# Moving the 16x16 substitution ahead in the order of steps, splitting its transfers between two queues, and realigning the tiles

**Trace summary.** One profiled execution on the slowest core, in us unless ns is written; L12 is line 12 of the kernel. 1 busy time (PEld: TensorE's weight loads), 2 busy tenths in 40 slices (PEclk: granted clock), 3 DMA queues, 4 the chain that ended last, 5 costly groups with the idle time before them and its releaser, 6 DMA issues.

```text
span 911.1 us, 13462 instructions
## 1 busy us (share of the span) xinstructions
PE 894.8 (98%) x4595; PEld 718.6 (79%) x4595; DVE 555.2 (61%) x972; ACT 291.6 (32%) x594; POOL 72.4 (8%) x138
## 2 busy tenths in 40 slices
PE   9999998999999999999999999999999999999998
PEld 7887776687888888888888888888888777567877
DVE  7248467346877777776653344397787463875554
ACT  6234456523322222222210111253221113454710
POOL 0000000000110001000010000000000000000000
PEclk9999999999999999999999999999999999999999
DMA  8766543253766555566555655568555232221553
GB/s 273 243 193 190 160 139 116 89 158 128 234 198 198 195 184 188 196 200 198 185 185 192 193 195 198 169 217 256 185 151 168 87 94 93 93 82 59 182 190 137
DMA packets 53861, 154.73 MB, mean 170 GB/s; under 512 B 9628, under 2 KB 15020, under 8 KB 53688
## 3 DMA queue, kind: packets, MB, share of 16 engines
q1 hardware_dynamic: 22320, 75.70, 26.3%
q0 software_dynamic: 19008, 69.21, 23.3%
q10 hardware_dynamic: 12488, 9.19, 3.3%
HBM read 149.60 MB, written 4.49 MB: 169 GB/s over the span
## 4 chain that ended last, share of the span: by engine, by line
PE 87%; DVE 5%; issue 3%; ACT 2%; DMA 2%; DVEq 0%; SPq 0%; POOLq 0%; ACTq 0%
PE bank L672 75%; DMA HI<-wstream 1%; PE bank L731 1%; DVE LO L1643 1%; PE bank L1113 1%; PE bank L809 1%; PE bank L1093 1%; PE bank L833 1%; PE bank L823 1%; DMA RAW<-wstream 1%; PE bank L1104 1%; PE bank L1024 0%; DVE SQ L1625 0%; PE bank L1046 0%; ACT GH L1234 0%
## 5 line engine op out<-in xcount | busy, mean ns | idle before, releaser
L672 PE MATMUL bank<-GH,HI 128*128 128x512 f32 (+1 forms) x724 | 293.0, 405 | 1.5 <-issue 1.5
L672 PE MATMUL bank<-GH,LO 128*128 128x512 f32 (+1 forms) x724 | 281.9, 389 | 0.0
L672 PE MATMUL bank<-GL,HI 128*128 128x512 f32 (+1 forms) x724 | 281.3, 389 | 0.0
L1643 DVE TENSOR_TENSOR LO<-RAW,HI 128x1024 fp32r<-128x1024 f32 x88 | 107.5, 1222 | 118.2 <-DMA HI<-wstream 117.2
L672 PEld LDWEIGHTS bank<-GH,HI 128*128 128x128 f32 x724 | 136.0, 188 | 36.8 <-issue 10.1
L672 PEld LDWEIGHTS bank<-GH,LO 128*128 128x128 f32 x724 | 135.9, 188 | 28.9
L672 PEld LDWEIGHTS bank<-GL,HI 128*128 128x128 f32 x724 | 136.3, 188 | 23.5
L654 POOL DMA_DIRECT2D HI<-wstream x132 | 69.8, 529 | 814.0 <-PE bank L672 804.1
L1355 ACT ACTIVATE YC<-AB,PAR 128x512 f32<-128x512 f32 x44 | 36.0, 818 | 140.6 <-DVE AB L1807 140.6
L672 PE MATMUL bank<-AH,HI 128*128 128x512 f32 x176 | 69.3, 394 | 0.0
L672 PE MATMUL bank<-AH,LO 128*128 128x512 f32 x176 | 69.0, 392 | 0.0
(11 more groups left out here) (310 smaller groups left out, 1159.0 us busy)
## 6 DMA issues: line engine op xcount, KB each, us to landing
RAW<-wstream SPq DMA_DIRECT2D x135, 512.0 KB, 3.7
HI<-wstream POOLq DMA_DIRECT2D x132, 512.0 KB, 4.9
X<-x_t SPq DMA_DIRECT2D x8, 256.0 KB, 7.5
NCB<-out_t ACTq DMA_DIRECT2D x8, 256.0 KB, 4.0
out_t<-X ACTq DMA_DIRECT2D x8, 256.0 KB, 5.6
XR<-out_t ACTq DMA_DIRECT2D x8, 256.0 KB, 3.6
out_t<-XR SPq DMA_DIRECT2D x7, 256.0 KB, 3.4
EG<-out_t ACTq DMA_DIRECT2D x1, 1024.0 KB, 4.6
```

The lines of the kernel that those rows point to most:

```text
L672: mm = pe.matmul(out, a, b, start=(first and n == 0), stop=(last and n == 2))
L1643: dve.tensor_tensor(LO[:, u % RING, :], RAW[:, u % RING, :], HI[:, u % RING, :].bitcast(F32), ALU.subtract).then_inc(unit_split, 1)
```

**Starting point.**

| what | value |
|---|---|
| median of 3 runs (lowest to highest) | 912.04 us (910.96 to 912.51) |
| the profiled execution's own time | 914.05 us |
| its span | 911.1 us |
| TensorE matmul busy | 894.8 us, 98% |
| VectorE busy | 555.2 us, 61% |
| ScalarE busy | 291.6 us, 32% |
| chain that ended last | TensorE 87%, VectorE 5%, issue 3%, ScalarE 2%, DMA 2% |

**Task.**

```python
m = jnp.where(strict, jnp.einsum('bhncd,bhnsd->bhncs', k_beta, kc) * decay, 0.0)
lmat = m + jnp.eye(CHUNK, dtype=m.dtype)
rhs = jnp.concatenate([v_beta, k_beta * jnp.exp(gc)[..., None]], axis=-1)
sol = lax.linalg.triangular_solve(lmat, rhs, left_side=True, lower=True, unit_diagonal=True)
```

**Change tried.** In the list of steps the substitution and the store of its result (`solve`, `scatter` 0) stand ahead of the last value step `dfv` 7, and the two decayed query products and the first block's inputs (`AQ` 2, `T2` 0, `AQ` 3) behind it. Of the eight transfers that take the blocks from NT to DRAM, and of the eight that bring the inverses to XI, ScalarE issues four and SP the other four, between its weight loads. The parameters PAR move to the end of memory, and the base shifts by 128 bytes, so that the tiles of the arena begin at a multiple of 512 bytes instead of 64 bytes off a multiple of 128.

```diff
                 [("gather", 1), ("AQ", 0), ("AQ", 1)],
-               [("AQ", 2), ("T2", 0), ("AQ", 3)], [("solve", 0), ("scatter", 0)]]
+               [("solve", 0), ("scatter", 0)], [("AQ", 2), ("T2", 0), ("AQ", 3)]]
...
-        here = [16512]
+        here = [16640]
...
-        PAR = place("PAR", [P, NPAR], F32)
...
+        PAR = place("PAR", [P, NPAR], F32, arena + 118 * KB)
...
+            with sp.Fori(1, U_DFQK // 4) as i:
                 for s in range(RING):
...
+                    load(i, s)
+            for u in range(U_DFQK, U_DFQK + 8):
+                load(u // 4, u % 4)
+                if u == U_DFQK + 1:
+                    sp.wait_ge(nt_made, NB)
+                    for q in range(4, P // SUB):
+                        r = slice(SUB * q, SUB * (q + 1))
+                        sp.dma_start(sub_blocks(896, q), NT[r, :, :, r].rearrange("p h b t -> p (h b) t"))\
+                          .then_inc(scratch_stored, 16)
+                elif u == U_DFQK + 5:
+                    sp.wait_ge(scratch_stored, STORED_XS)
+                    sp.wait_ge(zero_made, 2)
+                    for q in range(4, P // SUB):
+                        r = slice(SUB * q, SUB * (q + 1))
+                        sp.dma_start(XI[r, :, :, r].rearrange("p h b t -> p (h b) t"), sub_blocks(960, q))\
+                          .then_inc(scratch_landed, 16)
+            with sp.Fori(U_DFQK // 4 + 2, UNITS // 4) as i:
+                for s in range(RING):
+                    load(i, s)
...
                 elif what == "gather" and n == 0:
                     act.wait_ge(nt_made, NB)
-                    for q in range(P // SUB):
+                    for q in range(4):
...
                 elif what == "scatter":
                     act.wait_ge(scratch_stored, STORED_XS)
                     act.wait_ge(zero_made, 2)
-                    for q in range(P // SUB):
+                    for q in range(4):
```

More of the change, by code:

```diff
@@ L388, in build @@
         KB = 1024
+        assert arena % 512 == 0, arena
+        PAR = place("PAR", [P, NPAR], F32, arena + 118 * KB)
+        assert arena + 118 * KB + 4 * NPAR <= 229368, arena
         MT = place("MT", [P, 8, T], F32, arena)
@@ L631, in _, with load @@
             load_x(7)
-            with sp.Fori(1, UNITS // 4) as i:
-                for s in range(RING):
[L635 to L638, removed]
+            def load(i, s):
+                sp.wait_ge(unit_done, 4 * i + (s - RING + 1))
+                sp.dma_start(RAW[:, s, :],
+                             wstream[bass.ds(2 * i + s // 2, 1), :, 1024 * (s % 2):1024 * (s % 2 + 1)]
+                             .rearrange("o p n -> p (o n)")).then_inc(w_landed[s], 16)
+            with sp.Fori(1, U_DFQK // 4) as i:
+                for s in range(RING):
+                    load(i, s)
[17 more added lines that the diff above has]
+                    load(i, s)
             for m in range(KC - 1):
```

**After the run.** The edit cost 0.85% of the run time.

The changed kernel takes 920.0 us (median of 6 runs, 917.11 to 921.84) against 911.5 us before (6 runs, 910.71 to 912.51). The ratio is 1.0085, with a 95% interval of 1.0068 to 1.0102: slower by 0.0085 x 911.5 = 7.7 us (6.2 to 9.3); the two medians lie 8.5 us apart, inside that interval. The profiled execution took 920.39 us, its span is 918.7 us; TensorE's matmul time is 894.8 us in both.

What follows compares the result with a forecast made beforehand. The prediction took TensorE, busy for 98% of the span, to set the time. It added 6.0 us lost waiting for the DV copy to 912.0 us, giving 918.0 us, range 914.5 to 920.5, with 0.90 for slower.

Steps and rivals of the forecast that it cites:

- The pause: TensorE's first product of the next projection waits for ScalarE's first DV copy, from about 685 to 691.0: 6.0 us lost.
- The blocks land in MS: ScalarE issues four transfers ahead of the MS load instead of eight, estimated to bring MS about 1 us earlier, to 681.6.
- the sum: Kernel time before plus TensorE's loss at the next projection: 912.0 + 6.0 = 918.0 us.
- The new addresses: The aligned tiles change no instruction that bounds the time, so they were counted as nothing.
- The half of XI: SP's stored half of XI waits for a later product and moves back with TensorE; may add up to 1 us.
- The rival: MS lands early enough and shortened later stalls return the 6 us, leaving 912 us; chance of faster 0.05, no change 0.05.

**Why the prediction held, and which of its steps were off.**

The forecast was 918.0 us, 6.0 us above the kernel before; measured were 920.0 us, and 7.7 us by the ratio. The main cause is the one that was forecast. In the list of steps that all engines share, ScalarE's store of the substitution's result moved ahead of its four copies of the values (DV) out of PSUM. That store waits for the whole substitution, so the copies wait too, and the next projection on TensorE, which writes the first of those banks, stands still: 6.21 us in the trace. With only that line of the order put back the kernel took 910.4 us, with only that line changed in the old kernel 920.8 us, against 911.9 us for the kernel before. The trace has ScalarE idle for 15.28 us before the copies, ended by the substitution's last write. The Trainium skill, page "DMA: Bandwidth & Descriptors", section "Anatomy of one DMA — SWDGE (gpsimd) path", states that any semaphore wait happens on the issuing sequencer before dispatch, not in the DMA engines; the trace agrees, with ScalarE's 15.28 us.

Step by step:

- The pause, forecast at 6.0 us: 6.21 us. It is the difference of two times which both came out about 2 us earlier in this execution: TensorE reached the product at 683.0 instead of 685.0, the store went out at 688.0 instead of 690.0.
- The blocks land in MS, from which VectorE inverts them, 1 us earlier, because ScalarE issues four transfers ahead of that load instead of eight: this was an estimate that no row of the kernel before backed. The size was right, the reason is not shown. The four issues took 2.10 us instead of the 4.50 of the eight. But the load into MS was requested 674.80 - 667.74 = 7.1 us after the start of the last write of NT, the Gram matrices, and not sooner than the 676.34 - 669.84 = 6.5 us of before, since the request also waits for the stores to arrive. What came out faster was its landing, 4.7 us against 6.3; together that is 11.8 us instead of 12.8. In the other traces the same stretch took 10.6, 11.9 and 12.5 us with the split transfers and 12.8 us without them, so the gain varies from 0.3 to 2.2 us; why the load lands sooner stays open.
- The step that failed is the sum: it counted the pause and then had TensorE go on at its old pace. It went on at 1.2 GHz. The 24 matmuls behind the pause took 8.22 us instead of 5.48, 2.7 us more; with 27 extra matmuls in the pause they took 5.74 us and the kernel 916.9 us instead of 920.0.
- The new addresses were counted as nothing, on the ground that they change no instruction that bounds the time. That was wrong as well, on the other side: the 352 matmuls that read the high parts AH take 389 ns each instead of 394 and 392, and the down projection 119.0 us instead of 120.2. The matmuls that stream MH, also high parts, gain 0.3 us in the same way. With the order of before, the new addresses and the split transfers together are 1.5 us faster (910.4 us, ratio 0.9983, interval 0.9970 to 0.9996).
- The half of XI, the inverses, that SP fetches, for which up to 1 us was allowed: TensorE's first product with XI follows without a gap at 711.10, so it cost nothing.
- The rival, that later stalls give the loss back: they do not. The first product with XI starts 711.10 - 704.28 = 6.8 us later, and that offset is still 6.9 us in the attention behind it, where matmuls that stood at 785.42 in the chain now stand at 792.28.

With the terms as measured: 6.2 + 2.7 - 1.5 = 7.4 us, against 7.7 us by the ratio (6.2 to 9.3). The forecast of 6.0 us was near the outcome partly by luck, because two terms that it left out have opposite signs.

One hold lay behind the other, and the forecast saw only the first. With ScalarE's store moved behind the copies the pause went away, but TensorE then waited 3.31 us for the query products that VectorE now makes after the substitution, and the kernel took 916.6 us. Against the kernel with the whole order put back (910.4 us) that is 5.5 us by the ratios, from the query products behind the substitution alone; ScalarE's store ahead of the copies adds 3.8 us. In the full change the second hold does not show, because TensorE comes to it late enough: the 24 slow matmuls end at 697.41 us and it goes on without a gap. So moving ScalarE's store back behind the copies did not repair the change.

**What to carry to other kernels.**

In a list of steps that several engines walk, moving a step forward moves its wait forward on every engine that takes part in it; look, for each of them, at what stands right behind the step and who waits for that. When the first hold is gone, look for the next one behind it before counting the gain. Price an idle stretch of TensorE with the slow matmuls behind it, not by its length alone: here 6.2 us of pause brought 2.7 us more. Halving the issue of small transfers (4.50 to 2.10 us) does not bring their reader forward by as much: the reader also waits for them to arrive, and here its data came 0.3 to 2.2 us earlier, by the four traces with the split.

**What the runs showed of the hardware that was not expected.**

- After 6.2 us without work TensorE's granted clock stands at 0.50, and matmuls of 128x512 start 0.43 us apart until 694.48 us, 5.3 us after work resumed; before and after they start 0.23 us apart. After a pause of 7.2 us, in the old kernel with only the order changed, they start 0.43 us apart as well. In the one traced execution with a pause of 3.31 us the granted clock also stands at 0.50 behind it, from 691 to 697 us. The Trainium skill, page "TensorE: Matmul & The Clock Gate", section "Wait — 56ns, not 53.3ns?", gives 426.7 ns from start to start for 512 columns at 1.2 GHz; the trace agrees, with 0.43 us.
- In this kernel the matmuls of 512 columns that stream the float32r tile AH take 394 and 392 ns with the tile 64 bytes off a multiple of 128 (two traces), and 389 ns with it at a multiple of 512 (four traces); those that stream MH show 394 and 392 ns, and then 389 or 390. The low parts AL and ML, at addresses shifted the same way, went at 388 ns before and at 389 or 390 after. So the shift alone does not explain it, and why the high parts alone differ stays open.
